# Sums of the sample products: from reductions on VectorE to accumulating copies on ScalarE

**Profiler page.** How to read it: one execution, slowest core, us unless ns; L and a number is a source line. 1 busy time by engine, 2 the same in 40 slices (tenths; PEclk the granted TensorE clock), 3 DMA queues, 4 the chain that set the end, 5 groups by cost and what they waited for, 6 DMA issues and landing times. The chain is left out here.

```text
span 2487.3 us, 44019 instructions
## 1 busy us (share of the span) xinstructions
PE 2320.8 (93%) x18361; PEld 2214.0 (89%) x18361; DVE 1343.3 (54%) x1540; ACT 796.7 (32%) x984; POOL 409.7 (16%) x296
## 2 busy tenths in 40 slices
PE   7999999986779999999999999888989878999997
PEld 7999999873349999999999999887978768999997
DVE  4443445678854443445443345667676766553453
ACT  4222222214332222223222222454545352221223
POOL 0000012680003000003000003010101015545440
PEclk8999999987799999999999999899999989999999
DMA  5323325472532333323323322323232313546442
GB/s 139 84 82 105 85 80 174 149 206 78 151 95 68 85 89 98 90 77 104 97 81 93 102 72 83 99 66 99 69 89 69 94 56 84 139 131 178 132 134 93
DMA packets 430917, 254.86 MB, mean 102 GB/s; under 512 B 12162, under 2 KB 407786, under 8 KB 430752
## 3 DMA queue, kind: packets, MB, share of 16 engines
q1 hardware_dynamic: 430295, 253.08, 36.1%
q10 hardware_dynamic: 508, 0.18, 0.0%
HBM read 239.30 MB, written 14.60 MB: 102 GB/s over the span
## 5 line engine op out<-in xcount | busy, mean ns | idle before, releaser
L220 PE MATMUL PS<-hh,wh 128*128 128x260 f32 x3792 | 775.7, 286 | 27.5 <-DVEq L645 7.9
L220 PE MATMUL PS<-hh,wl 128*128 128x260 f32 x3792 | 769.1, 285 | 0.0
L220 PE MATMUL PS<-hl,wh 128*128 128x260 f32 x3792 | 767.8, 284 | 0.0
L220 PEld LDWEIGHTS PS<-hh,wh 128*128 128x128 f32 x3792 | 591.3, 190 | 39.6 <-issue 22.8
L220 PEld LDWEIGHTS PS<-hh,wl 128*128 128x128 f32 x3792 | 588.7, 190 | 0.3
L220 PEld LDWEIGHTS PS<-hl,wh 128*128 128x128 f32 x3792 | 587.8, 190 | 0.3
L197 DVE TENSOR_TENSOR wl<-raw,wh 128x2048 fp32r<-128x2048 f32 (+2 forms) x194 | 451.7, 2328 | 183.6 <-ACT wh L193 182.3
L193 ACT ACTIVATE wh<-raw 128x2048 fp32r<-128x2048 f32 (+2 forms) x194 | 352.5, 1817 | 313.3 <-PE PS L220 281.7
L220 PE MATMUL PS<-hid_l,wh 128*128 128x260 f32 x1408 | 283.7, 283 | 0.0
L220 PE MATMUL PS<-hid_h,wh 128*128 128x260 f32 x1408 | 283.2, 282 | 0.0
L220 PE MATMUL PS<-hid_h,wl 128*128 128x260 f32 x1408 | 283.0, 282 | 0.0
(11 more groups left out here) (308 smaller groups left out, 2305.3 us busy)
## 6 DMA issues: line engine op xcount, KB each, us to landing
raw<-in_ffn_gate_dram SPq DMA_DIRECT2D x88, 512.0 KB, 4.0
raw<-in_ffn_up_dram SPq DMA_DIRECT2D x88, 512.0 KB, 5.3
raw<-in_ffn_down_dram SPq DMA_DIRECT2D x64, 384.0 KB, 4.0
raw<-in_ffn_down_dram SPq DMA_DIRECT2D x64, 320.0 KB, 3.6
raw<-in_m_in_proj_dram SPq DMA_DIRECT2D x40, 512.0 KB, 5.2
ms_b<-in_state_ssm_dram SPq DMA_DIRECT2D x64, 256.0 KB, 5.0
page<-in_cache_sb_v_dram SPq DMA_DIRECT2D x48, 256.0 KB, 2.9
raw<-in_ab_in_proj_dram SPq DMA_DIRECT2D x20, 512.0 KB, 5.3
```

Of the source, the lines that this page charges most:

```text
L220: ins = pe.matmul(out, x[:, k0, c:c + m], y[:, k, half * H2:(half + 1) * H2], start=k == 0 and a == 0, stop=k == nk - 1 and a == 2)
```

**Starting point.**

- time, median of three runs: 2489.83 us (2485.96 to 2490.01)
- time of the profiled execution: 2488.98 us
- its span: 2487.3 us
- TensorE matmuls busy: 2320.8 us (93%)
- VectorE busy: 1343.3 us (54%)
- ScalarE busy: 796.7 us (32%)
- GpSimd busy: 409.7 us (16%)

**Computes.**

```python
def step(hc, inp):
    at, sc = inp
    return jnp.exp(at)[..., None, None] * hc + sc, hc
...
y_off = jnp.einsum('bclgn,bcghpn->bclghp', cf, h_prev) * jnp.exp(a_cs)[..., None]
return (y_diag + y_off).reshape(b, t, g, hg, p), h_last
```

**Change tried.** The sum over the last axis of a sample's product moves from one reduction over four blocks on VectorE to four copies on ScalarE, one for each block, each written onto its own input with the sum going into `ysm`. On ScalarE the sample of head hd-1 comes after the decays of head hd+2 and the SiLU, ahead of the first tap of the next unit. The last sample comes after the loop, ahead of the copy of the state.

```diff
@@ ScalarE
+                        def sample_y(b):
+
+                            k = g * B + b
+                            act.wait_ge(S["ms_prod"], k + 1)
+                            for j in range(GB):
+                                c = ms_b[:, k % NR, j, :]
+                                ins = act.activation(c, c, ACT.Copy, accum_out=ysm[:, j, b:b + 1])
+                            ins.then_inc(S["ms_y"], 1)
+
...
                             if hd >= 1 and head_unit(g, hd - 1):
                                 silu(head_unit(g, hd - 1))
+                            if hd >= 1:
+                                sample_y(hd - 1)
                             if unit and hd < HPG - 1:
                                 first(unit)
+                        sample_y(B - 1)
                         act.wait_ge(S["ho_tr"], g + 1)
@@ VectorE
-                        def sample_y(b):
-                            k = g * B + b
-                            dve.wait_ge(S["ms_prod"], k + 1)
-                            dve.tensor_reduce(ysm[:, :, b], ms_b[:, k % NR, :, :], AX.X, ALU.add)\
-                                .then_inc(S["ms_y"], 1)
-
...
                             if hd >= 1 and head_unit(g, hd - 1):
                                 conv(head_unit(g, hd - 1))
-                            if hd >= 1:
-                                sample_y(hd - 1)
...
-                        sample_y(B - 1)
```

**Effect.** New time over old: 1.0053, so slower.

The kernel became slower: 2500.97 us (median of five runs, 2499.66 to 2502.0) against 2486.33 us for the kernel before in five runs. The ratio is 1.0053, with a 95% interval from 1.0039 to 1.0068, so the change costs about 13 us.

What follows compares the result with a forecast made beforehand. VectorE and TensorE were taken to share the limit in the four loops of heads. Some 30 us of ScalarE overrun, with at most 21.6 us taken back, was put at +12 us: 2502 us, range 2485 to 2521.

Steps and rivals of the forecast that it cites:

- +12 us: Four loops of heads: likeliest net cost, some 30 us of ScalarE overrun less part taken back by look-ahead and VectorE's saving.
- A sample was put at 1.92 us: ScalarE, loops of heads: four accumulating copies of 0.48 us per sample, 15.3 us a loop, 61 us for the stage.
- overrun its idle time: ScalarE, four loops: even with perfect filling, too much work by 1.0 us in the second and 3.8 us in the third.
- What ScalarE makes late, others wait for: Loops of heads: TensorE and VectorE wait for ScalarE's late decays, first taps, SiLU, squares and split of y; no separate size.
- VectorE's saving: Four loops: 32 reductions leave VectorE, 21.6 us or 5.4 us a loop; with the look-ahead, at most 21.6 us comes back.
- The rival: Loops: ScalarE's waits swallow the copies, 21.1 us of waits for VectorE shrink by about half; near 2479 us; faster: chance 0.15.
- half of ScalarE's idle time: Four loops: if about half of ScalarE's idle time can take up the copies, the overrun is some 30 us.

**Why the prediction was right, and where it was not.**

The main cause of the loss is the place of two sums. In each of the first three loops, ScalarE three times splits a tile of weights: it copies the tile's high part, and VectorE then makes the low part. The sums of samples 4 and 5 stand ahead of the third split in ScalarE's program and delay it by 2.34 us. VectorE, which has that split ahead of work that TensorE needs, waits 3.34 us for it in each of three groups (1.00 us of this remains with the sums all but left out), and TensorE waits 4.75 us instead of about 1.5 us ahead of the matmuls of the means, the next step behind the loop. With that split moved ahead of the two sums, and all the sums still on ScalarE, TensorE's wait fell by the same 2.34 us in the first loop, to 2.40 us, and the kernel took 2489.83 us: a ratio of 1.0004 to the kernel before, where the change had 1.0053. With the kernel before and 2.34 us of copies that nobody needs put at that place in three groups, the ratio was 1.0033.

The forecast was +12 us: a cost on ScalarE above what VectorE's relief gives back. The direction held, and the size too: the ratio 1.0053 is about 13 us. The terms behind it did not all hold.

- A sample was put at 1.92 us, from 277 ns for the activation plus 202 ns for the read of the accumulator, and all samples at 61 us. That term was mis-sized: the two durations must not be added. Copies start 0.29 us apart, as the read (188 ns) runs under the next copy, so a sample costs 1.17 us. ScalarE's busy time grew by 37.1 us. The timeline of the accumulating squares before the change already showed it (starts at 2428.78, 2429.05 and 2429.30 us, 0.25 to 0.27 us apart).
- ScalarE was to overrun its idle time, with about 43 to 49 us of work in stretches of 43 to 50 us. This step failed. ScalarE was busy 35 to 36 of 46 us in the first three loops and 40.7 of 51 us in the last. What cost the time was the order of its work: idle time behind the split was no help to a split that stood behind the sums. In the first loop ScalarE idled 2.97 us right after that split.
- What ScalarE makes late, others wait for: this held. But the list (decays, first taps, SiLU, squares, the split of y) left out the item that mattered, the split of the weights. VectorE holds it ahead of the evacuation of the unit, and so the convolution, the last gates and the squares all came late.
- VectorE's saving was to give back at most 21.6 us. With the sums all but left out the ratio was 0.9966, so the relief alone is worth about 8 us. That makes the full cost of the sums on ScalarE some 22 us (0.87% of the time, from 0.9966 to 1.0053). Of this about 12 us (0.49%) is the third split, some 3 us (0.12%) the second split and that of the last group together, and about 6 us (0.26%) remained with these splits moved ahead as well; what they consist of was not separated.
- The rival, copies swallowed by ScalarE's waits and an end near 2479 us, did not come about, though half of it is real: with the sums all but left out the kernel took 2479.77 us.

That the size came out was luck, as two errors cancelled: the work was put 1.6 times too high (61 us against 37.1), and what its place would cost was not in the sum. The forecast let half of ScalarE's idle time, 31 us in four loops, take up the work. By that rule the real 37 us overrun it by 6 us, which is less than the 8 us of relief, and no loss would have been forecast.

**What to carry to other kernels.**

Before work is moved to an engine with idle time, find in its timeline what stands next behind the new place, and who waits for that. Here 2.34 us ahead of one split, in each of three groups, cost 12 us of the 22 us that all the sums cost; with the same copies behind that split, the 12 us were gone. The engine's share of busy time, 77 to 78% in these loops, did not show this. Where two engines pass an item such as a split of weights from one to the other, keep it ahead of all work that nobody waits for yet.

**What the runs showed of the hardware.**

- An accumulating copy of 128 columns lasts 295 ns and its read 188 ns, yet the next copy starts 292 ns after the one before it. The Trainium skill, "ScalarE: Activation LUTs", section "What ACT_TABLE_LOAD costs", gives 186 ns plus 0.833 ns per column for an activation with constant scale and bias, which is an estimate of 293 ns here, and says that neighbours overlap by 93 ns. The 295 ns agree with it. The pitch of 292 ns shows next to none of that overlap between one copy and the next. The copy behind a SiLU does show it: in the first loop it starts at 1696.75 us, 0.10 us ahead of the SiLU's end (1695.68 + 1.17). Whether it is the read that keeps copies from overlapping was not tested.
- Behind the longer wait TensorE's matmuls were slower too. In the first loop before, the granted clock was 1.00 (2.4 GHz) from 1705.3 to 1711 us, with a wait of 1.47 us, and the 16 matmuls took 3.74 us. After, with a wait of 4.74 us, the granted clock was 0.72 in the wait and 0.65 behind it, which is in part the lower level of 1.2 GHz, and the matmuls took 5.81 us. The windows before, and then after (us, TensorE busy, granted clock, DMA share, GB/s):

```profile
1705.30:1711.00 5.70, 4.23 (x22) 1.00 0.90 254
```

```profile
1705.20:1710.00 4.80, 0.06 (x1) 0.72 0.40 113
1710.00:1716.00 6.00, 6.00 (x19) 0.65 0.66 179
```

- The wait does not settle the clock by itself. With the third split moved, a wait of 2.40 us in the first loop was followed by matmuls of 5.43 us at a granted clock of 0.68; with the sums all but left out, a wait of 2.41 us at the same place by 3.75 us at 1.00. The windows of these matmuls, in that order:

```profile
1708.10:1713.50 5.40, 5.37 (x17) 0.68 0.79 214
```

```profile
1706.10:1709.90 3.80, 3.76 (x18) 1.00 0.67 191
```

  So a part of the loss and of its return, up to 2 us a group, is the clock and not the wait alone.
